# Expert blocks of a mixture-of-experts decoder step: pairs of a 128-row pass and a 64-row pass

**Profiler page.** One profiled execution on the slowest core, in us unless ns is written; L12 is line 12 of the kernel. 1 busy time (PEld: TensorE's weight loads), 2 busy tenths in 40 slices (PEclk: granted clock), 3 DMA queues, 4 the chain that ended last, 5 costly groups with the idle time before them and its releaser, 6 DMA issues. The chain is left out here.

```text
span 3423.4 us, 34603 instructions
## 1 busy us (share of the span) xinstructions
PE 3093.3 (90%) x13590; PEld 2128.8 (62%) x13590; DVE 980.4 (29%) x1843; ACT 579.4 (17%) x1310; POOL 535.2 (16%) x544
## 2 busy tenths in 40 slices
PE   7999999994699999999999889999995999999993
PEld 4556776772477777787787778888553444444441
DVE  3222222224333443443444332221123101111113
ACT  2111111110022222222222231111000111011110
POOL 3212112222222221231222110000000000000002
PEclk9999999996699999999999779999996999999997
DMA  5002002006010110110000155610215988888874
GB/s 205 7 10 87 22 16 69 29 28 220 22 25 1 26 26 1 26 26 22 5 26 26 55 179 173 207 32 21 103 50 204 359 313 311 320 312 313 318 288 167
DMA packets 155413, 398.13 MB, mean 116 GB/s; under 512 B 10587, under 2 KB 93787, under 8 KB 142943
## 3 DMA queue, kind: packets, MB, share of 16 engines
q1 hardware_dynamic: 143406, 353.19, 29.4%
q0 software_dynamic: 7264, 26.28, 2.1%
q10 hardware_dynamic: 4608, 16.78, 1.2%
HBM read 327.47 MB, written 68.95 MB: 116 GB/s over the span
## 5 line engine op out<-in xcount | busy, mean ns | idle before, releaser
L438 PE MATMUL at_p<-ring,hT 128*128 128x512 f32 x1152 | 531.9, 610 | 1.6 <-PEq L2476 1.6
L996 PE MATMUL dn_p<-hT,ring 128*128 128x344 f32 x1536 | 481.0, 459 | 5.0 <-DVE dn_rs L1320 5.0
L438 PEld LDWEIGHTS at_p<-ring,hT 128*128 128x128 f32 x1152 | 304.3, 273 | 161.0 <-issue 80.6
L996 PEld LDWEIGHTS dn_p<-hT,ring 128*128 128x128 f32 x1536 | 282.1, 193 | 127.2 <-DVE dn_rs L1320 6.5
L2365 PE MATMUL ex_y_ps<-ring,ex_hidT 128*128 128x512 f32 x512 | 228.1, 598 | 13.1 <-DVE ex_hidT L2390 13.1
L1764 PE MATMUL mx_prod<-hT,ring 128*128 128x256 f32 (+1 forms) x1024 | 234.9, 383 | 2.9 <-PEq L2476 2.9
L2346 PE MATMUL ex_ps_g<-ring,ex_xT 128*128 128x512 f32 x512 | 226.7, 596 | 0.9 <-DVE ex_xT L2377 0.9
L2350 PE MATMUL ex_ps_u<-ring,ex_xT 128*128 128x512 f32 x512 | 224.9, 592 | 0.0
L1764 PEld LDWEIGHTS mx_prod<-hT,ring 128*128 128x128 f32 x1024 | 195.6, 191 | 31.6 <-issue 3.1
L2387 DVE TENSOR_TENSOR ex_hid<-ex_ps_u,ex_gated 128x512 f32<-128x512 f32 x32 | 22.1, 692 | 650.6 <-PE ex_ps_u L2350 650.6
L2346 PEld LDWEIGHTS ex_ps_g<-ring,ex_xT 128*128 128x128 f32 x512 | 97.9, 191 | 124.2 <-issue 124.2
(11 more groups left out here) (375 smaller groups left out, 4000.1 us busy)
## 6 DMA issues: line engine op xcount, KB each, us to landing
ring<-in_w_e_gate SPq DMA_DIRECT2D x32, 2048.0 KB, 8.7
ring<-in_w_e_up SPq DMA_DIRECT2D x32, 2048.0 KB, 7.9
ring<-in_w_e_down SPq DMA_DIRECT2D x32, 2048.0 KB, 9.2
ring<-in_w_in SPq DMA_DIRECT2D x13, 2048.0 KB, 14.1
y_scratch<-tails SPq DMA_DIRECT2D x12, 2048.0 KB, 8.5
ring<-in_w_in SPq DMA_DIRECT2D x32, 512.0 KB, 6.6
y_scratch<-ex_y ACTq DMA_DIRECT2D x32, 512.0 KB, 8.9
ring<-in_cache_swa_kv SPq DMA_DIRECT2D x6, 2048.0 KB, 13.8
```

Source lines behind the costliest of these rows:

```text
L438: mm = nc.tensor.matmul(bank, perm_tokens(m.hT, g, t, k), weights[:, k, :], start=(k == 0), stop=(k == KD - 1))
L996: mm = nc.tensor.matmul(bankp[j][:, 0:C3], weights[:, k, WPOS[part], :], m.hT[:, k, j * C3:(j + 1) * C3], start=(k == 0), stop=(k == KD - 1))
```

**Old kernel.**

- Median of 3 runs: 3436.6 us (3434.82 to 3437.76)
- The profiled execution: 3425.55 us
- Its span, first to last instruction: 3423.4 us
- PE busy: 3093.3 us, 90% of the span
- PE's weight loads busy: 2128.8 us, 62%
- DVE, ACT, POOL busy: 29%, 17%, 16%
- Mean granted clock of PE: 0.944 of full speed
- Moved by DMA: 398.13 MB, mean 116 GB/s

**Reference program.**

```python
lg = hf @ w_rg + b_rg                           # 4 expert groups
gsel = jnp.argmax(lg, axis=-1)                  # top 1 group
le_sel = (hf @ w_re + b_re)[group gsel]         # 8 experts in it
top_v, top_i = lax.top_k(le_sel, 2)             # top 2 experts
...
yb = (silu(xblk @ w_gate[e]) * (xblk @ w_up[e])) @ w_down[e]   # per block of rows of one expert
y = segment_sum(yb * row_w)                     # back to the tokens
```

**Patch.** The rows of an expert are no longer cut into blocks of 128 alone. They are counted in units of 64. Two units make a heavy block (up to 128 rows); a single unit that is left over is a light block (up to 64 rows). Here that gives 16 heavy and 16 light blocks. The loop still runs over pairs: p = 0 is the heavy pass and p = 1 is the light pass.

- The heavy pass is what a block was before.
- The light pass has stationary operands of 64 columns. Its gate product goes to PSUM partitions 0 to 63 and its up product to partitions 64 to 127 of another bank, step of k by step of k in turn. The two halves of the down product go side by side in the same way. Gather, copies and store handle 64 rows.
- Routing computes counts of both kinds with scans of 5 steps, and owners with one more product on PE. `upto_mask` (lines 2131, 2132) and the comparison of 50 blocks with 32 ends (2212) go.
- SP asks for five of the first six weight tiles in routing, at `owners_ready`. The sixth (down of the light block, slot 5) is asked for at the start of the experts' stage, where the wait for the first two gathers (lines 2285, 2286) goes.
- `y_scr` grows from 48 to 64 blocks of 128 rows, and so the fills of the mix stage from 12 to 16.

The core of the diff:

```diff
-MAXB = 50
+MAXH = 32
+COLS = 2 * MAXH + 1
+LIGHT = 64
...
                 sp.wait_ge(S["owners_ready"], 1)
-                first = nc.values_load(m.block_expert[0:1, 0:1], engines=(CE.SP,), min_val=0, max_val=NE - 1)
-                load_expert(sp, m, 0, first, 0)
-                load_expert(sp, m, 1, first, 0)
+                for p in range(2):
+                    e = nc.values_load(m.block_expert[0:1, MAXH * p:MAXH * p + 1], engines=(CE.SP,), min_val=0,
+                                       max_val=NE - 1)
+                    for w in range(3 - p):
+                        load_expert(sp, m, w, e, p)
...
+                pe.wait_ge(S["begun_ready"], 1)
+                nc.tensor.matmul(owners.rearrange("p w c -> p (w c)"), m.ones[0:NE, :], begun.rearrange("p w c -> p (w c)"),
+                                 start=True, stop=True).then_inc(S["owners_counted"], 1)
...
+                step(nc.vector.tensor_tensor(over.rearrange("p e j w -> p e (j w)"), bcast(cnt.unsqueeze(2), [P, NE, 18]),
+                                             bcast(by64[:, 0:18].unsqueeze(1), [P, NE, 18]), ALU.is_gt))
+                step(nc.vector.tensor_reduce(blocks.rearrange("p w e -> p e w"), over.rearrange("p e j w -> p e w j"),
+                                             AX.X, ALU.add))
+                lights, heavies = blocks[:, 0], blocks[:, 1]
...
+                for i in range(5):
+                    src, dst = sums[i % 2], sums[1 - i % 2]
+                    step(nc.vector.tensor_tensor(dst[:, :, 16:16 + NE], src[:, :, 16:16 + NE],
+                                                 src[:, :, 16 - 2 ** i:16 + NE - 2 ** i], ALU.add))
+                n_lights, n_heavies = ends[:, 0, NE - 1:NE], ends[:, 1, NE - 1:NE]
+                step(nc.vector.tensor_tensor(total, n_lights, n_heavies, ALU.add))
+                step(nc.vector.tensor_tensor(pairs_by, bcast(total, [P, MAXH]), by2[:, 0:MAXH], ALU.is_gt))
                 step(nc.vector.tensor_reduce(pairs, pairs_by, AX.X, ALU.add))
+                step(nc.vector.tensor_tensor(pairs, pairs, n_heavies, ALU.max))
...
+                nc.vector.tensor_tensor(begun, bcast(count_f[0:NE, 0:MAXH].unsqueeze(1), [NE, 3, MAXH]),
+                                        bcast(end_of[0:NE].unsqueeze(2), [NE, 3, MAXH]), ALU.is_ge
+                                        ).then_inc(S["begun_ready"], 1)
...
+                dve.wait_ge(S["owners_counted"], 1)
+                step(nc.vector.tensor_copy(owner, owners))
...
+                step(nc.vector.tensor_copy(m.block_expert[:, 0:MAXH], of_heavy))
+                nc.vector.tensor_copy(m.block_expert[:, MAXH:2 * MAXH], of_light).then_inc(S["owners_ready"], 1)
...
+                step(nc.vector.tensor_tensor(small, row, bcast(limit.unsqueeze(1), [P, T, NE]), ALU.is_gt))
+                step(nc.vector.tensor_tensor(small, small, bcast(jump.unsqueeze(1), [P, T, NE]), ALU.mult))
+                step(nc.vector.tensor_tensor(row, row, small, ALU.add))
+                step(nc.vector.tensor_tensor(row, row, bcast(first_heavy.unsqueeze(1), [P, T, NE]), ALU.add))
...
-                sp.wait_ge(x_landed[0], 16)
-                sp.wait_ge(x_landed[1], 16)
-                first, second = (nc.values_load(m.block_expert[0:1, p:p + 1], engines=(CE.SP,), min_val=0,
-                                                max_val=NE - 1) for p in range(2))
-                load_expert(sp, m, 2, first, 0)
-                for w in range(3):
-                    load_expert(sp, m, w, second, 1)
+                load_expert(sp, m, 2, expert_of(0, 1), 1)
                 with sp.Fori(1, n) as i:
                     for p in range(2):
                         b = i * 2 + p
-                        e = nc.values_load(m.block_expert[0:1, bass.ds(b, 1)], engines=(CE.SP,), min_val=0, max_val=NE - 1)
+                        e = expert_of(i, p)
...
-                    nc.gpsimd.indirect_dma_start(x[:, p, :], None, m.h2_scr,
-                                                 bass.IndirectOffsetOnAxis(column[:, p:p + 1], 0)
+                    r = rows_of[p]
+                    nc.gpsimd.indirect_dma_start(x[0:r, p, :], None, m.h2_scr,
+                                                 bass.IndirectOffsetOnAxis(column[0:r, p:p + 1], 0)
...
+                pe.wait_ge(S["x_padded"], 1)
...
+                    b = i * 2 + 1
+                    pe.wait_ge(g_landed[1], i * 16 + 16)
+                    pe.wait_ge(u_landed[1], i * 16 + 16)
+                    pe.wait_ge(S["xT_ready"], b * 2 + 2)
+                    pe.wait_ge(S["silu_done"], b + 1)
+                    for k in range(KD):
+                        for side, bank, w, sem in ((low, g_ps, wg[1], "gate_done"), (high, u_ps, wu[1], "up_done")):
+                            mm = nc.tensor.matmul(bank[side, :], xT[:, 1, k, 0:LIGHT], w[:, k, :],
+                                                  start=(k == 0), stop=(k == KD - 1))
+                            if k == KD - 1:
+                                mm.then_inc(S[sem], 1)
+                    pe.wait_ge(x_landed[0], i * 16 + 32)
+                    turn_x(0, 0)
+                    pe.wait_ge(S["hid_ready"], b + 1)
+                    turn_hid()
+                    turn_x(0, 1)
+                    pe.wait_ge(S["hidT_ready"], b + 1)
+                    pe.wait_ge(d_landed[1], i * 16 + 16)
+                    pe.wait_ge(S["y_copied"], b * 2 + 1)
+                    for k in range(4):
+                        for half, side in enumerate((low, high)):
+                            mm = nc.tensor.matmul(y_ps[side, half, :], hidT[:, 1, k, 0:LIGHT],
+                                                  wd[1][:, k, 512 * half:512 * (half + 1)],
+                                                  start=(k == 0), stop=(k == 3))
+                            if k == 3:
+                                mm.then_inc(S["down_done"], 1)
...
+                nc.vector.memset(x[high, 1, :], 0.0).then_inc(S["x_padded"], 1)
...
-                        nc.vector.tensor_tensor(hid, u_ps, gated, ALU.mult).then_inc(S["hid_ready"], 1)
+                        nc.vector.tensor_tensor(hid[0:r], u_ps[side], gated[side], ALU.mult).then_inc(S["hid_ready"], 1)
...
-                        nc.vector.tensor_copy(hidT[:, p], h_ps).then_inc(S["hidT_ready"], 1)
+                        nc.vector.tensor_copy(hidT[:, p, :, 0:r], h_ps[:, :, 0:r]).then_inc(S["hidT_ready"], 1)
...
-                        nc.scalar.activation(gated, g_ps, ACT.Silu).then_inc(S["silu_done"], 1)
+                        if p == 0:
+                            nc.scalar.activation(gated, g_ps, ACT.Silu).then_inc(S["silu_done"], 1)
+                        else:
+                            nc.scalar.activation(gated[high], g_ps[low], ACT.Silu).then_inc(S["silu_done"], 1)
...
-                        act.dma_start(m.y_scr[bass.ds(b * P, P), :], y[:, p, :]).then_inc(y_stored[p], 16)
+                        act.dma_start(m.y_scr[bass.ds((i + MAXH * p) * P, r), :], y[0:r, p, :]).then_inc(y_stored[p], 16)
...
-    m.y_scr = nc.dram_tensor("y_scratch", [(MAXB - 2) * P, D], F32, kind="Internal").ap()
+    m.y_scr = nc.dram_tensor("y_scratch", [2 * MAXH * P, D], F32, kind="Internal").ap()
```

More of the change, by code:

```diff
@@ L2091, in stage_route @@
         e2, s2, pg = (sb(x, [P, T]) for x in ("e2", "s2", "pg"))
-        blocks, ends, start = (sb(x, [P, NE]) for x in ("blocks", "ends", "start"))
         before = sb("before", [P, T + 1, NE])
-        over = sb("over", [P, NE, 9])
-        ends_by = sb("ends_by", [P, NE, NE])
+        over = sb("over", [P, NE, 9, 2])
+        blocks = sb("blocks", [P, 2, NE])
+        sums = [sb(f"sums{i}", [P, 2, 16 + NE]) for i in range(2)]
+        ends = sums[1][:, :, 16:16 + NE]
+        first = sb("first", [P, 2, NE])
+        limit, jump, early = (sb(x, [P, NE]) for x in ("limit", "jump", "early"))
+        shifted_ends = sb("shifted_ends", [P, 3, NE])
+        on_expert = sb("on_expert", [P, 3, NE])
+        end_of = sb("end_of", [P, 3])
+        begun = sb("begun", [NE, 3, MAXH])
         row = sb("row", [P, T, NE])
+        small = sb("small", [P, T, NE])
         dest = sb("dest", [P, 2, T])
[L2098 to L2101, removed]
+        owner = sb("owner", [P, 3, MAXH])
+        pairs_by = sb("pairs_by", [P, MAXH])
+        total, pairs, shift = (sb(x, [P, 1]) for x in ("total", "pairs", "shift"))
         dest_i = sb("dest_i", [P, 2 * T], I32)
@@ L2205, in _ @@
                 cnt = before[:, T]
-                step(nc.vector.tensor_tensor(over, bcast(cnt.unsqueeze(2), [P, NE, 9]),
-                                             bcast(by128[:, 0:9].unsqueeze(1), [P, NE, 9]), ALU.is_gt))
-                step(nc.vector.tensor_reduce(blocks, over, AX.X, ALU.add))
-                step(nc.vector.tensor_tensor(ends_by, upto_mask, bcast(blocks.unsqueeze(1), [P, NE, NE]), ALU.mult))
-                step(nc.vector.tensor_reduce(ends, ends_by, AX.X, ALU.add))
@@ L2218, in _ @@
```

(15 more changed lines are left out.)

141 lines of the change are left out of this document (85 added, 56 removed).

**Outcome.** Change in run time: -4.0%.

The changed kernel takes 3298.99 us (median of 4 runs, 3296.33 to 3300.5), the kernel before, timed beside it, 3437.18 us: a ratio of 0.9601 with an interval of 0.9582 to 0.9619. The forecast was 3291 us, range 3275 to 3330. In a second set of 5 runs the changed kernel took 3292.65 us (ratio 0.958, 0.9561 to 0.96). The profiled execution took 3296.33 us.

The account below looks back on a forecast made before the run. PE was taken to bound the experts' stage, with DMA some way behind. Light-pass saving -152, routing +3.2, early tiles +3 and a last copy +0.6 sum to -145 us: from 3436.6 to 3291 us, range 3275 to 3330.

Parts of the forecast that it names:

- What bounds the stage: Experts' stage: PE sets the pace at 23.3 us per block, with DMA some way behind at 308 GB/s.
- The light pass: Experts' stage: 13.8 us, bounds 13.2 to 15.3, instead of 23.3; over 16 light blocks a saving of 152 us.
- The steps that the prediction lists up to the turn: Light pass, after gate and up: SiLU, DVE's hidden tile, then PE's turn of it, put at 1.60 us after the slots.
- Narrow rows as a price for 64 columns: Light pass: slot cost of 0.429 us for 64 columns at two positions, taken from trace rows with 8 columns.
- The rival in which loads are paid: Light pass: each of 24 slots pays its weight load, 73 us in all, giving 3364 us; chance 0.06.
- The rival in which positions take turns: Light pass: the two positions run one after the other, 0.858 us per slot, +20 us, giving 3456 us; chance 0.04.
- DMA at nothing: Experts' stage: DMA costed at 0, since a pair needs 33.2 us of transfers at 427 GB/s against 37.1 us.
- The rival's 361 GB/s: Experts' stage: DMA becomes the bound at 361 GB/s, a pair takes 39.2 us, +34, giving 3325 us; chance 0.14.
- Routing: Routing stage: removed and added steps on DVE's chain net to +3.2 us, bounds 1.5 and 6.
- The early tiles: Start of the experts' stage: five tiles asked for early gain 0 and delay the first gather, +3 us, bounds 0 and 6.6.
- Fills and combine: Mix and combine stages: four more fills cost 0, and combine reads as many rows as before, 0.
- One copy more at the end: End of the last down product: both halves finish together, so one more ACT copy is exposed, +0.6 us.

Follow-up runs that it names:

- both_light: Changed kernel with the heavy pass run as a light one too, rows 64 to 127 of heavy blocks not computed: 3236.91 us.
- positions_apart: Changed kernel with all light-pass products of one column position issued ahead of all of the other, for gate/up and down: 3393.67 us.
- two_early: Changed kernel with two weight tiles asked for in routing, the other four after the first gathers landed: 3290.89 us, ratio 0.9572.
- sixth_after_gather: Changed kernel with five tiles early, the sixth asked for only after both first gathers landed: 3287.52 us, ratio 0.9572.

**Why the prediction was right, and where its steps were off.**

- **What bounds the stage** held: PE, with no wait for a tile in any pair. The earlier trace rows said it by the idle gap between DMA's 314 GB/s and what a backlog moves.
- **The light pass** was put at 13.8 us and takes 13.48; the heavy pass at 23.3 and takes 23.53, since part of the four changes of mode falls to it: its gate product takes 6.96 us by the starts where it took 6.87, its down product 7.06 where it took 6.97. The pair is 37.0 us against 37.1, the saving 153.6 against 152. From the end of the gate and up slots to the down product it is 2.98 us (3005.13, one slot behind the last start, to 3008.12), forecast 2.96; the copy of half width takes 0.42, taken as 0.45. The steps that the prediction lists up to the turn make 1.55 us, not its 1.60; the turn came 1.64 after the slots, since DVE started 0.10 behind the SiLU's end (3005.34 + 0.59 to 3006.03), a step that isn't in the list.
- **Narrow rows as a price for 64 columns** The earlier trace rows carried over: 0.43 us per slot, weight loads hidden. The rival in which loads are paid is out. The rule that the Trainium skill states for it (TensorE: Matmul & The Clock Gate, Part 3: a load overlaps a running product only if their row groups differ) doesn't describe these rows, where both positions use all 128 rows. The same part of the Trainium skill also lets a load go ahead that targets the background weight buffer; no run here tells which case this is. The rival in which positions take turns is out too: positions_apart shows what part of it would cost, +100 us.
- **DMA at nothing** held, but its cover was mis-sized. The 427 GB/s is a backlog at the start of the stage, and 397 is what the mix of the stage sustains: 35.7 us of cover for 37.0, not 33.2 for 37.1. That the term could still be left at nothing, with 1.3 us to spare, was partly luck. The rival's 361 GB/s, from scaling a partly used share up, was as far off on the other side. The Trainium skill's 358 GB/s per core (DMA: Bandwidth & Descriptors, Specifications) would have made a pair 39.5 us, an estimate from that page; 386 GB/s in the pair and 397 in both_light lie above it. A note on the same page of the Trainium skill (Measured) gives that figure for both cores of a pair streaming at once, and here the kernel runs on one core.
- **Routing**: +3.2 forecast, +2.9 measured.
- **The early tiles** are the term of the sum that was too small. "The gather now starts 3 us later, into the tail of that backlog: +3 us, bounds 0 and 6.6" measured +6.9 in the gather (11.7 us against 4.84), just outside its bound. The first heavy gate product took 1.4 us longer on top, which the sum did not have either, but that difference comes and goes with the same early tiles (8.71 to 10.21 us). The prediction had the first transposition some 6 us later; counted from the first iota it came 9.8 us later. The bound was a median landing among a backlog. Counting bytes would have done better: DMA moved 9.37 of the five tiles' 10.49 MB by 2624 us and 4.01 MB behind that, namely the rest, the sixth tile and the gathers. At 427 GB/s that is 9.4 us. The prediction named the sixth tile beside the gathers and then gave it no price. The runs put the whole at 6.8 and 8.0 us in the stage, 7.0 of it in the gather.
- **Fills and combine** at nothing: no cost is seen outside the spread of those stages. One copy more at the end was put at +0.6; from the end of the last down slots to combine's first gather it is 6.1 us where it was 5.2, +0.8.

The sum by measured terms is -153.6 + 2.9 + 6.9 + 1.4 + 0.8 = -141.6, against -145 forecast; the table's two columns say -141.4. The two sets of runs give -138 and -145. The profiles show where the difference between two such sets can lie: against the first profile of before, the stages ahead of routing and combine are 6.9 and 5.7 us longer in the changed kernel's first profile, 0.8 and 0.0 in its second.

Of the kernels that compute every row, two_early and sixth_after_gather have the shortest experts' stages, 6.3 to 8.0 us below that of the change as it is. The times of the runs tell neither from the other, nor from the change.

**What to carry to other kernels.**

A product whose stationary operand fills half of PE's columns costs as much as one that fills all. Put two of them side by side, issued in turn, and the pair costs one; what then comes due is the chain behind them, which lay beside the second product. A prefetch that was issued earlier than anyone needed it was paid here by the next small transfer that someone waited for: count the bytes still queued at that moment.

**What was not expected of the hardware.**

- With two column positions, instructions didn't start strictly in the order of issue: in three kernels the first of the second position started beside the fourth-last ahead of it, past three that waited for the first position.
- After PE had stood idle for 5.1 us in both_light, its next products ran at a granted clock of 0.50, that is 1.2 GHz: slots of 0.86 us for some 5 us, then 0.43 again. So a wait for a tile costs PE more than its own length, about 2.5 us here for six slots. In both_light DMA sets the pace, so the time doesn't show it.
- DMA kept 397 GB/s over 260 us with weight tiles, gathers and stores in one mix (both_light), and 427 over 40 us at the start of the stage in the kernel before.
- Combine takes 49 to 63 us for the same code, and the difference goes with how fast its gathers land: in the two profiles of before, 49.1 and 62.7 us with medians of 5.8 and 6.6 us, DVE waits 34.4 and 48.2 us for them.
